# One more group with seven products in the first MLP block of the later quarters, and the quarters written out

**Profile.** The page is one execution under the profiler, slowest core; times in us unless marked ns, Lnnn a source line. Parts: engine busy times, 40 slices in busy tenths (PEclk is TensorE's granted clock), DMA queues, the critical chain, the costliest instruction groups (busy, mean ns, idle before and its releaser), DMA issues.

```text
span 1621.0 us, 19990 instructions
## 1 busy us (share of the span) xinstructions
PE 1614.0 (100%) x7406; PEld 1341.8 (83%) x7406; DVE 1182.3 (73%) x1301; ACT 872.5 (54%) x1025; POOL 4.8 (0%) x13
## 2 busy tenths in 40 slices
PE   9999999999999999999999999999999999999998
PEld 8888888888888888888888888888888888888887
DVE  5877767555477777766665678887788787887877
ACT  6855444443455555544345566655665466556663
POOL 0000000000000000000000000000000000000000
PEclk9999999999999999999999999999999999999999
DMA  9766565555665666676556656566565656666654
GB/s 327 278 189 186 165 194 156 157 169 163 176 180 183 206 196 191 192 265 197 185 189 191 208 186 194 179 209 197 191 198 183 212 179 196 202 202 192 192 189 149
DMA packets 150134, 315.91 MB, mean 195 GB/s; under 512 B 9120, under 2 KB 9760, under 8 KB 149280
## 3 DMA queue, kind: packets, MB, share of 16 engines
q1 hardware_dynamic: 150048, 314.72, 61.6%
HBM read 312.59 MB, written 2.10 MB: 194 GB/s over the span
## 4 chain that ended last, share of the span: by engine, by line
PE 94%; DMA 2%; DVE 1%; ACT 1%; issue 1%; SPq 0%; DVEq 0%; ACTq 0%
PE bank L1996 42%; PE bank L1809 36%; PE bank L2099 9%; PE bank L2017 3%; DMA raw<-in_w_mem_kv 2%; PE bank L1828 2%; DVE wlo L1120 1%; ACT whi L647 1%; PE bank L1843 1%; PE bank L1948 0%; PE bank L1870 0%; PE bank L1910 0%; PE bank L1969 0%; DVE sm L1181 0%; DVE junk L1180 0%
## 5 line engine op out<-in xcount | busy, mean ns | idle before, releaser
L1120 DVE TENSOR_TENSOR wlo<-raw,whi 128x1024 fp32r<-128x1024 f32 x490 | 594.6, 1225 | 323.4 <-ACT whi L647 319.8
L647 ACT ACTIVATE whi<-raw 128x1024 fp32r<-128x1024 f32 x490 | 515.0, 1058 | 518.2 <-PE bank L1809 252.0
L1809 PE MATMUL bank<-whi,lhs_a 128*128 128x512 f32 x1280 | 397.3, 392 | 0.0
L1996 PE MATMUL bank<-whi,lhs_a 128*128 128x512 f32 x1248 | 385.3, 390 | 0.0
L1809 PEld LDWEIGHTS bank<-whi,lhs_a 128*128 128x128 f32 x1280 | 238.0, 188 | 47.7
L1996 PEld LDWEIGHTS bank<-whi,lhs_a 128*128 128x128 f32 x1248 | 233.8, 188 | 48.2
L1809 PE MATMUL bank<-wlo,lhs_a 128*128 128x512 f32 x640 | 249.5, 390 | 0.0
L1996 PE MATMUL bank<-wlo,lhs_a 128*128 128x512 f32 x624 | 243.1, 390 | 0.0
L1996 PE MATMUL bank<-whi,lhs_b 128*128 128x512 f32 x768 | 237.5, 391 | 0.0
L1996 PEld LDWEIGHTS bank<-whi,lhs_b 128*128 128x128 f32 x768 | 143.6, 188 | 29.4
L1996 PE MATMUL bank<-wlo,lhs_b 128*128 128x512 f32 x384 | 149.6, 390 | 0.0
(11 more groups left out here) (257 smaller groups left out, 1629.3 us busy)
## 6 DMA issues: line engine op xcount, KB each, us to landing
raw<-in_w_in SPq DMA_DIRECT2D x208, 512.0 KB, 3.8
raw<-in_w_up SPq DMA_DIRECT2D x96, 512.0 KB, 3.8
raw<-in_w_down SPq DMA_DIRECT2D x96, 512.0 KB, 4.5
raw<-in_w_out SPq DMA_DIRECT2D x32, 512.0 KB, 4.2
raw_f<-in_w_up SPq DMA_DIRECT2D x16, 1024.0 KB, 4.9
raw_f<-in_w_down SPq DMA_DIRECT2D x16, 1024.0 KB, 5.0
raw<-in_w_mem_kv SPq DMA_DIRECT2D x30, 512.0 KB, 6.3
raw<-in_w_conv_out SPq DMA_DIRECT2D x16, 512.0 KB, 4.6
```

The costliest lines, as they stand in the source:

```text
L647: act.activation(whi[n % RING], raw[slot], ACT.Copy).then_inc(hi_ready, 1)
L1120: dve.tensor_tensor(wlo[n % RING], raw[plain(n) % RING], whi[n % RING].bitcast(F32), ALU.subtract).then_inc(lo_ready, 1)
L1809: last = pe.matmul(dst, lhs[:, part, k + kk, s], w[:, kk, :], start=(k + kk == 0 and i == 0), stop=(k + kk == tiles - 1 and i == 2))
L1996: last = pe.matmul(bank[2 * side + tok], lhs[:, part, PK * k + kk, P * tok:P * (tok + 1)], w[:, kk, :], start=(at + kk == 0 and i == 0), s ...
```

**Starting point.**

| | before |
|---|---|
| time, median of 3 runs | 1623.67 us (1623.13 to 1623.91) |
| span of the profiled execution | 1621.0 us |
| PE busy | 1614.0 us (100%), 7406 matmuls |
| DVE busy | 1182.3 us (73%) |
| ACT busy | 872.5 us (54%) |
| granted clock of TensorE | full in every slice of the page |
| one remainder of a ring piece (DVE, L1120) | 1225 ns |
| one rounding of a ring piece (ACT, L647) | 1058 ns |
| first T sum (DVE, L1537) | 1224 ns |
| rounding of half of T (ACT, L904) | 1047 ns |
| remainder of T (DVE, L1546) | 2288 ns |
| remainder of a fast group's weights (DVE, L1552) | 1755 ns |
| rounding of a fast group's weights (ACT, L912) | 1488 ns |

**Computes.**

```python
D_MODEL = 2048
SEQ = 256
D_FF = 4 * D_MODEL
...
        h2 = _rms(x, norm2_g)
        x = x + jnp.square(jax.nn.relu(h2 @ w_up)) @ w_down
```

**Patch.** In quarters 1 to 3 the first up block has fast groups at places 1, 4 and 7, over the pairs 3, 5 and 7, where it had two at 4 and 7. Quarter 0 and all other blocks keep their groups. Since pair 5 now wants S sums too, a third set (s_up_third) is made in quarter 0. In the first block of the later quarters ScalarE and VectorE get a new order. All quarters are written out on SyncE, ScalarE and VectorE, and waits there are on constants; the indices follow the new count of fast groups.

```diff
-K_ORDER = ((0, 1, 2, 4, 3, 5, 6, 7),) * 3 + ((0, 1, 3, 2, 4, 7, 5, 6),)
-FAST_AT = ((4, 7), (4, 7), (4, 7), (2, 5))
-FAST_K = (3, 7)
+ORDER_4_7, ORDER_2_5, ORDER_1_4_7 = (0, 1, 2, 4, 3, 5, 6, 7), (0, 1, 3, 2, 4, 7, 5, 6), (0, 3, 1, 2, 5, 4, 6, 7)
+FIRST_QUARTER = ((ORDER_4_7, (4, 7)),) * 3 + ((ORDER_2_5, (2, 5)),)
+LATER_QUARTER = ((ORDER_1_4_7, (1, 4, 7)),) + FIRST_QUARTER[1:]
+UP_K, DOWN_K = (3, 5, 7), (3, 7)
...
+def fast_at(q, blk):
+    return (LATER_QUARTER if q else FIRST_QUARTER)[blk][1]
...
+            s_up_third = mlp_only.enter_context(nc.sbuf_tensor("s_up_third", [P, 2, 4, P], F32R))
...
         @block.scalar
...
+                if q:
+                    t_hi_of(0, 1)
                 upper(0, 0)
                 if q:
                     c_copy(0, 0)
-                left(0, 1)
+                    c_copy(0, 1)
+                    fast(0, 1)
+                else:
+                    upper(0, 1)
+                    t_hi_of(0, 4)
+                upper(0, 2)
                 if q:
-                    c_copy(0, 1)
-                right(0, 1)
-                t_hi_of(0, 4)
-                upper(0, 2)
+                    t_hi_of(0, 4)
                 upper(0, 3)
                 fast(0, 4)
...
-            quarter(0, 0)
-            with act.Fori(0, QUARTERS - 1) as i:
-                quarter(1, i)
+            for q in range(QUARTERS):
+                quarter(q)
...
         @block.vector
...
                 if q:
+                    t_of(0, 1)
                     sums(q - 1, 3, 0, 1)
                 left(0, 0)
                 if q:
                     sums(q - 1, 3, 2)
                 right(0, 0)
                 if q:
-                    x_to_sums(FF_BLOCKS * q - 1, 1, base=by_b)
-                t_of(0, 4)
-                lower(0, 1)
-                if q:
+                    t_lo_of(0, 1)
+                    x_to_sums(FF_BLOCKS * q - 1, 1)
+                    fast(0, 1)
                     down_result(q - 1, 3, 0)
                     down_result(q - 1, 3, 1)
-                lower(0, 2)
-                t_lo_of(0, 4)
-                lower(0, 3)
+                    lower(0, 2)
+                    t_of(0, 4)
+                    lower(0, 3)
+                    t_lo_of(0, 4)
+                else:
+                    t_of(0, 4)
+                    lower(0, 1)
+                    lower(0, 2)
+                    t_lo_of(0, 4)
+                    lower(0, 3)
                 fast(0, 4)
```

More of the change, by code:

```diff
@@ L141, in taken_at, with k_order @@
     return 18 + b if b < 2 else end(b) + 3
-K_ORDER = ((0, 1, 2, 4, 3, 5, 6, 7),) * 3 + ((0, 1, 3, 2, 4, 7, 5, 6),)
-FAST_AT = ((4, 7), (4, 7), (4, 7), (2, 5))
-FAST_K = (3, 7)
-FASTS = sum(len(at) for at in FAST_AT)
+ORDER_4_7, ORDER_2_5, ORDER_1_4_7 = (0, 1, 2, 4, 3, 5, 6, 7), (0, 1, 3, 2, 4, 7, 5, 6), (0, 3, 1, 2, 5, 4, 6, 7)
+FIRST_QUARTER = ((ORDER_4_7, (4, 7)),) * 3 + ((ORDER_2_5, (2, 5)),)
+LATER_QUARTER = ((ORDER_1_4_7, (1, 4, 7)),) + FIRST_QUARTER[1:]
+UP_K, DOWN_K = (3, 5, 7), (3, 7)
+def k_order(q, blk):
+    return (LATER_QUARTER if q else FIRST_QUARTER)[blk][0]
+def fast_at(q, blk):
+    return (LATER_QUARTER if q else FIRST_QUARTER)[blk][1]
 GROUPS = KT // PK
@@ L199, in is_fast @@
         return False
-    _, blk, at, _ = ff_place(n)
-    return at in FAST_AT[blk]
+    q, blk, at, _ = ff_place(n)
+    return at in fast_at(q, blk)
 def plain(n):
@@ L209, in fast_index @@
 def fast_index(q, blk, at):
-    return FASTS * q + sum(len(f) for f in FAST_AT[:blk]) + FAST_AT[blk].index(at)
+    before = [divmod(b, FF_BLOCKS) for b in range(FF_BLOCKS * q + blk)]
+    return sum(len(fast_at(*b)) for b in before) + fast_at(q, blk).index(at)
 def last_fast(q, blk):
-    return fast_index(q, blk, FAST_AT[blk][-1])
+    return fast_index(q, blk, fast_at(q, blk)[-1])
 def freed_by(n):
@@ L339, in build @@
         sel, junk = two_views("sel", [P, FH, P], F32R, "junk", [P, TOK * COLS], F32)
+        with ExitStack() as mlp_only:
+            s_up_third = mlp_only.enter_context(nc.sbuf_tensor("s_up_third", [P, 2, 4, P], F32R))
         prob = sb("prob", [P, 520], F32)
@@ L373, in build @@
         gt_raw = [gt_raw_a[:], gt_raw_b[:]]
+        s_up = [s_up_two[:, :, 0], s_up_third[:], s_up_two[:, :, 1]]
+        s_downs = [s_down[:, :, u] for u in range(len(DOWN_K))]
         wf_raw, b_f = col[:, R_WF:R_BF], col[:, R_BF:R_ALL]
@@ L497, in _, with load @@
         def _(sp):
[L498 to L503, removed]
+            def load(n, src):
+                if n >= RING:
                     sp.wait_ge(lo_ready, n - RING + 1)
@@ L574, in load_ff @@
                     else:
-                        sp.wait_ge(lo_ready, base + (freed_by(n) + 1))
+                        sp.wait_ge(lo_ready, freed_by(n) + 1)
                     sp.dma_start(raw_f[:].rearrange("p (k s) n -> p k (s n)", k=PK), src).then_inc(fast_landed, 16)
                     return
-                sp.wait_ge(lo_ready, base + (freed_by(n) + 1))
+                sp.wait_ge(lo_ready, freed_by(n) + 1)
                 slot = plain(n) % RING
                 sp.dma_start(raw[slot], src).then_inc(landed[slot], 16)
[L582 to L594, removed]
+            for quarter in range(QUARTERS):
+                for n in load_order(quarter):
+                    q, blk, at, side = ff_place(n)
+                    pair = k_order(q, blk)[at]
+                    k = slice(PK * pair, PK * (pair + 1))
                     c = WIDE * (blk % UPS) + COLS * side
@@ L599, in _ @@
                     if blk < UPS:
-                        src = w_up[:, k, bass.ds(i * D + (D + c), width)]
+                        load_ff(n, w_up[:, k, D * q + c:D * q + c + width])
                     else:
-                        src = w_down_rows[:, bass.ds(i * KT + (KT + k.start), PK), c:c + width]
-                    load_ff(n, src, base=i * FF_PIECES)
+                        load_ff(n, w_down[q, :, k, c:c + width])
             for c in range(NBD - 1):
@@ L639, in _, with split, empty @@
         def _(act):
-            def split(n, base=0, base16=0):
+            def split(n):
                 slot = plain(n) % RING
-                act.wait_ge(landed[slot], base16 + 16 * (plain(n) // RING + 1))
+                act.wait_ge(landed[slot], 16 * (plain(n) // RING + 1))
                 if n >= RING:
-                    act.wait_ge(piece_used, base + (n - RING + 1))
+                    act.wait_ge(piece_used, n - RING + 1)
                 act.activation(whi[n % RING], raw[slot], ACT.Copy).then_inc(hi_ready, 1)
-            def empty(b, outs, scale, func=ACT.Copy, base=0):
-                act.wait_ge(piece_used, base + (max(end(b) + 1, KT)))
+            def empty(b, outs, scale, func=ACT.Copy):
+                act.wait_ge(piece_used, max(end(b) + 1, KT))
                 for tok in range(TOK):
@@ L876, in _, with plain_hi @@
                 gate_upper(7, jb)
-            def plain_hi(g, k, dst, base=0, bk=None):
-                act.wait_ge(tr_made, base + (g + 1))
+            def plain_hi(g, k, dst, bk=None):
+                act.wait_ge(tr_made, g + 1)
                 act.activation(dst[:, 0, k:k + PK, :],
@@ L892, in a_copy, with s_hi, t_upper, fast_upper @@
                 last.then_inc(a_copied, 1)
[L894 to L898, removed]
+            def s_hi(i, dst):
+                act.wait_ge(s_made, 4 * (i + 1))
+                act.activation(dst[:, 0], s_raw[:], ACT.Copy).then_inc(s_hi_ready, 1)
+            def t_upper(f, n_before):
                 if n_before is not None:
-                    act.wait_ge(piece_used, base_n + (n_before + 1))
+                    act.wait_ge(piece_used, n_before + 1)
                 for h in range(2):
-                    act.wait_ge(t_made, base * 3 + (3 * f + 1 + 2 * h))
+                    act.wait_ge(t_made, 3 * f + 1 + 2 * h)
                     act.activation(t_hi[:, 2 * h:2 * h + 2, :], t_raw[:, 2 * h:2 * h + 2, :],
                                    ACT.Copy).then_inc(t_hi_ready, 1)
-            def fast_upper(n, f, base=0, base_f=0):
-                act.wait_ge(fast_landed, base_f * 16 + 16 * (f + 1))
-                act.wait_ge(piece_used, base + (n + 2 - RING))
+            def fast_upper(n, f):
+                act.wait_ge(fast_landed, 16 * (f + 1))
+                act.wait_ge(piece_used, n + 2 - RING)
                 r = n % RING
@@ L930, in wo_events @@
                             g, pair = G_X2 + 2 * j + a, 2 * j + a
-                            if pair in FAST_K:
+                            if pair in UP_K:
                                 act.wait_ge(tr_made, g + 1)
-                                if FAST_K.index(pair):
-                                    act.wait_ge(s_made, 4 * FAST_K.index(pair))
+                                if UP_K.index(pair):
+                                    act.wait_ge(s_made, 4 * UP_K.index(pair))
                                 a_copy(tr_bank(g), R_N2 + PK * pair)
```

(148 more changed lines are left out.)

56 lines of the change are left out of this document (27 added, 29 removed).

**Estimate beforehand.** TensorE was taken to bound the MLP, busy in every slice. Two waits less the matmuls saved, 3 x (0.9 + 1.5 - 0.68), some 5 us, gave 1628.8 us; predicted 1628.5 us, range 1622.5 to 1632.0.

**Outcome.** The kernel now needs 0.53% more time.

| | before | with the change |
|---|---|---|
| median of 5 runs | 1623.13 us (1622.29 to 1623.91) | 1631.57 us (1630.78 to 1633.02) |
| ratio | | 1.0053, 95% interval 1.0042 to 1.0064 |
| span of the profiled execution | 1621.0 us | 1628.0 us |
| TensorE matmuls | 7406 | 7397 |

A forecast was written before the change was run, and what follows sets the result against it.

The forecast's parts named there:

- Nine matmuls fewer give 2.04 us: On TensorE, each new seven-product group has 21 matmuls instead of 24, saving 0.68 us; three groups save 2.04 us.
- Writing the loops out is worth nothing: Loops sit on engines with slack, so writing the quarters out was counted as nothing.
- VectorE is done with group 1's remainder at 1106.4, and TensorE waits 0.9 us: At place 1 of each later quarter, VectorE's queue ends at 1106.4 after group 1's pieces are wanted; TensorE waits about 0.9 us.
- The single T buffer makes TensorE wait 1.5 us for group 3: In each later quarter, load, T sums, conversions and lower part take 11.0 us against TensorE's 9.5 us work: 1.5 us wait.
- the size of the sum: Over three later quarters: 3 x (0.9 + 1.5 - 0.68), some 5 us more, to 1628.8 us, 0.3% slower.
- The strongest other way, nothing waits and 1621.6 us: VectorE and ScalarE, without loop register work, arrive in time; only 2.04 us saved, 1621.6 us; faster was given 0.06.
- the terms of the first wait: VectorE's queue from 1092.14 to 1106.4 at place 1, including T sums 2.6, T remainder 2.2 and x sums 2.3 us.

**Why the prediction was right in its direction and short by three us.**

The forecast was 1628.5 us, 0.3% slower, in a range of 1622.5 to 1632.0; the change came to 1631.57 us, 0.53% slower (0.42 to 0.64%).

The main cause of the loss is that TensorE, which had no wait in the MLP, waits twice in each of the three later quarters for VectorE's remainders (the low parts of the weights): 1.06 us each time inside the new seven-product group at place 1 (group 1), and 2.39, 1.17 and 1.37 us in front of group 3, the plain group ahead of the seven-product group at place 4 (first trace; distance between two matmul starts, less the usual 0.227 us). That is 8.1 us against 2.0 us of matmuls saved. Without the third group, but with the quarters written out and the third set of S sums made, the kernel took 1622.92 us, as before; with the groups at places 1 and 7 only, 1626.18 us, with only the first of the two waits.

Point by point:

- *Nine matmuls fewer give 2.04 us.* The count fell by nine at an unchanged pitch of 0.227 us; the gain is there, and the waits cost four times as much.
- *Writing the loops out is worth nothing.* Right: 0.9998 (0.9989 to 1.0007) without the third group.
- *VectorE is done with group 1's remainder at 1106.4, and TensorE waits 0.9 us.* It was done at 1106.64, and the wait was 1.06 us, in every quarter. That it was VectorE's queue is shown by adding x after the remainder instead of ahead of it: the wait went. Only half the time stayed won, since VectorE runs nearly without a gap here and the next pieces were late by 0.51 us instead.
- *The single T buffer makes TensorE wait 1.5 us for group 3.* The chain was right (load, T sums, half of T rounded, then group 3's pieces), and so nearly was the size in quarters 2 and 3 (1.17 and 1.37 us). The buffer that holds it up is the one of the weights, raw_f: its load went out at 1106.67, when VectorE's remainder in group 1 had ended. In quarter 1 the load, sized from one in the kernel before with 5.2 us between group 4's remainder and the next T sums, took 6.04 us from issue to T sums, against 4.82 and 5.02 in the others, and the wait was longer by the same amount. In every quarter the wait is that time less 3.6 to 3.7 us: a load in a chain without slack passes its own spread on to the end. With the left piece of group 3 converted ahead of the T sums the wait fell to 0.36 us in all quarters, 0.31 us came back in the group at place 4, and the time fell to 1628.74 us: the order behind the load made most of it.
- *The step that failed is the size of the sum.* It held 0.9 + 1.5 us of waits a quarter; measured were 2.7 us on average, and 0.11 us more behind each wait, when the second matmul comes late: with the 2.0 us saved, 6.8 us of span in place of 5. What the sum had no term for is the clock. When the same kernel was profiled again, TensorE's granted clock stood at half, its 1.2 GHz level, behind the longest pause, for 1.6 us of lost time (span 1630.0 against 1628.0 us). The rest of the 8.4 us in the median lies inside the span, but its cause is not settled: the first trace, with 1628.0 us, has the shortest span of its five executions, whose median is 1629.5. Five of the nine executions of the changed kernel have a mean granted clock of 0.998, as the second trace has, and no recorded execution of the kernel before is under 0.999; that the clock fell in all five is likely, not shown. The longest span, 1632.6 us, has 0.999, so the clock is not all of it.
- *The strongest other way, nothing waits and 1621.6 us.* It did not come. Even with group 3's left piece ahead of the T sums and x added after group 1's remainder the kernel took 1625.06 us (1.0010, 1.0001 to 1.0019), just clear of the kernel before on the slow side.

The Trainium skill, "VectorE: DVE Perf Modes", gives in its section on the TRN2 errata 691 ns for an fp32 two-tensor add of 512 elements and 2291 ns for 2048. The trace agrees: 692 and 2286 ns for the shorter T sums and T's remainder (additions and subtractions). Back to back they start every 0.61 to 0.73 and 2.2 us, which the terms of the first wait used, and VectorE's finish was foretold to 0.2 us.

**What to carry to other kernels.**

Saving matmuls on a bound TensorE pays only if the helpers' work that it brings fits into the very stretch where it falls: VectorE was idle for a quarter of this kernel, yet at the turn of a quarter it had some 14 us of queued work with 0.7 us of gaps, so that a saving of 0.68 us cost 2.7. Where the start of a block is also where the sums of the last one are combined, as here, try other places first for a scheme that needs more vector work (other places for the third group were not run). And where one buffer serves two such groups, count the chain from its release (load, sums, split) against the work that TensorE still has, and let pieces that don't need the buffer go through the helpers ahead of that chain.

**What the runs showed of the hardware.**

A pause costs more than its length. At the full clock the second matmul after each of these waits started 0.34 us after the first, not 0.227 (the pair's record is 0.73 us, not 0.62). And after one pause of 2.43 us TensorE, full at 2.4 GHz until then, ran at a granted clock of 0.50 (1.2 GHz) and started a matmul of 512 columns every 0.427 us for some 3.4 us, 1.6 us lost; after pauses of 2.23 us and less in the two traces of this kernel it did not fall. What decides between the two was not tried.

The Trainium skill, "TensorE: Matmul & The Clock Gate", section "Wait — 56ns, not 53.3ns?", gives 426.7 ns between starts at 512 columns at the lower clock, and the trace agrees (0.427 us). At the full clock it gives 215.7 ns, where this kernel's stream of matmuls, each with a weight load of its own, measures 227: here the measurement decides.

The 1 MB load of group 4's weights took 6.0 and 6.3 us from issue to T sums in the first later quarter of both traces, and 4.8 to 5.0 us in the others. Why that one is slower is open. It is not peculiar to the change: the kernel before has one of 5.85 us too, in the last quarter (issued at 1552.0), among others of 4.9 to 5.2 us.
